# Moving six hi/lo weight-split steps of VectorE and ScalarE within the gated-DeltaNet layer of a hybrid decoder trunk

### What is the reference?

```python
def reference(x, ...):
    h = x
    for layer in range(DEPTH):              # 2
        h = h + 0.5 * swiglu_ffn(rms_norm(h, ffn1_norm[layer]), ffn1_w_gate_up[layer], ffn1_w_down[layer])
        hn = rms_norm(h, mix_norm[layer])
        if layer % N_MIXERS == 0:
            h = h + swa_sink_attention(hn, cos, sin, ...)
        else:
            h = h + gated_deltanet(hn, ...)
        h = h + 0.5 * swiglu_ffn(rms_norm(h, ffn2_norm[layer]), ffn2_w_gate_up[layer], ffn2_w_down[layer])
    return rms_norm(h, final_norm)

def gated_deltanet(h, w_in, conv_w, A_log, dt_bias, norm_w, w_out):
    proj = h @ w_in
    qkv, z, b, a = jnp.split(proj, ...)
    qkv = jax.nn.silu(causal_depthwise_conv4(qkv, conv_w))
    q, k, v = jnp.split(qkv, [GDN_QK_W, 2 * GDN_QK_W], axis=-1)
    q, k = l2_normalize(q) * (GDN_DK ** -0.5), l2_normalize(k)
    beta = jax.nn.sigmoid(b)
    g = -jnp.exp(A_log) * jax.nn.softplus(a + dt_bias)
    o = chunk_gated_delta_rule(q, k, v, g, beta)     # 8 heads of 128, unit-triangular solves
    o = o * lax.rsqrt(jnp.mean(o * o, axis=-1, keepdims=True) + NORM_EPS) * norm_w * jax.nn.silu(z)
    return o.reshape(B, S, GDN_V_W) @ w_out
```

### What does the change do?

It reorders splits, and adds or removes no arithmetic. With U = U_GDN:

- On ScalarE, at the end of each group, `split_hi(U+8g+11)` goes behind the two copies of the transposed head outputs (g_oT_hi).
- On VectorE, group 1: `split_lo(U+12)` goes ahead of the scaling and convolution of q; `split_lo(U+15)` goes from behind the A matrices to ahead of the scaling of v and of A; `split_lo(U+18)` goes from behind the levels of the triangular inverse to behind the gated head outputs.
- On VectorE, at the end of group 1, `o_lo(1)` goes behind `split_lo(U+18)` and `split_lo(U+19)`; it stood ahead of `split_lo(U+19)`.

```diff
@@ ScalarE
                 act.wait_ge(o_inv, g + 1)
                 act.activation(sc[:, 7], sc[:, 11], ACT.Sqrt).then_inc(o_root, 1)
-                split_hi(U_GDN + 8 * g + 11)
                 for t in range(TT):
                     act.wait_ge(g_fill, FILLS_G * g + FILL_O + t + 1)
                     act.activation(g_oT_hi[:, HG * g:HG * (g + 1), t * P:(t + 1) * P],
                                    bank[4 + t][:].rearrange("p (h n) -> p h n", h=HG),
                                    ACT.Copy).then_inc(o_hi_ready, 1)
+                split_hi(U_GDN + 8 * g + 11)
@@ VectorE
             for g in range(NG):
                 hs = slice(HG * g, HG * (g + 1))
+                if g:
+                    split_lo(U_GDN + 8 * g + 4)
                 conv_scale(g, 0)
                 conv(g, 0, not g)
                 if g:
-                    split_lo(U_GDN + 8 * g + 4)
                     o_lo(g - 1)
                     split_lo(U_GDN + 8 * g + 5)
...
                     z.then_inc(decay_diff, 1)
-                if g == 0:
-                    split_lo(U_GDN + 8 * g + 7)
+                split_lo(U_GDN + 8 * g + 7)
                 conv_scale(g, 2)
...
                     z.then_inc(A_ready, 1)
-                if g:
-                    split_lo(U_GDN + 8 * g + 7)
                 conv(g, 2)
...
-                if g == NG - 1:
-                    split_lo(U_GDN + 8 * g + 9)
-                split_lo(U_GDN + 8 * g + 10)
+                split_lo(U_GDN + 8 * g + (10 if g < NG - 1 else 9))
                 dve.wait_ge(O_psum, TT * g + 1)
...
                     z.then_inc(O_final, 1)
-                if g == NG - 1:
-                    o_lo(g)
-                split_lo(U_GDN + 8 * g + 11)
+                for n in range(11 if g < NG - 1 else 10, 12):
+                    split_lo(U_GDN + 8 * g + n)
+            o_lo(NG - 1)
             for d in range(OUT_UNITS - 2):
                 split_lo(U_GDN_OUT + d + RING)
             ffn(3, 1.0)
```

### Where does the old version spend its time?

One profiled execution on the slowest core, in us unless ns is written; L12 is line 12 of the kernel. 1 busy time (PEld: TensorE's weight loads), 2 busy tenths in 40 slices (PEclk: granted clock), 3 DMA queues, 4 the chain that ended last, 5 costly groups with the idle time before them and its releaser, 6 DMA issues.

```text
span 1034.6 us, 14364 instructions
## 1 busy us (share of the span) xinstructions
PE 1023.9 (99%) x5302; PEld 868.0 (84%) x5302; DVE 601.6 (58%) x845; ACT 526.9 (51%) x783; POOL 60.3 (6%) x120
## 2 busy tenths in 40 slices
PE   8999999999999999999999999999999999999997
PEld 7888888887888888888888888899999988888886
DVE  5645555576565554535645553688597665554643
ACT  7445443457464434436435443577567655434532
POOL 0000000110000000000000000414205100000000
PEclk9999999999999999999999999999999999999999
DMA  9765465343346565563665465343242347566521
GB/s 326 238 200 173 173 233 201 136 163 113 98 135 225 162 208 197 204 194 105 216 198 180 169 238 196 115 164 123 82 143 82 123 143 244 162 195 210 203 82 41
DMA packets 124302, 175.73 MB, mean 170 GB/s; under 512 B 7360, under 2 KB 97760, under 8 KB 124256
## 3 DMA queue, kind: packets, MB, share of 16 engines
q1 hardware_dynamic: 121552, 172.77, 50.1%
q10 hardware_dynamic: 2704, 2.33, 0.7%
HBM read 174.02 MB, written 1.06 MB: 169 GB/s over the span
## 4 chain that ended last, share of the span: by engine, by line
PE 97%; ACT 1%; DVE 1%; DMA 0%; issue 0%; ACTq 0%; DVEq 0%
PE bank L1642 29%; PE bank L1644 29%; PE bank L1643 29%; PE bank L2014 2%; PE bank L1706 2%; PE bank L2008 2%; PE bank L1917 1%; PE bank L1663 1%; PE bank L1852 1%; PE bank L1883 1%; PE bank L1782 1%; PE bank L2111 0%; DMA h_row<-in_ffn_norm 0%; DVE x_sb L1156 0%; PE bank L1851 0%
## 5 line engine op out<-in xcount | busy, mean ns | idle before, releaser
L1121 DVE TENSOR_TENSOR w_lo<-w_raw,w_hi 128x2048 fp32r<-128x2048 f32 x152 | 345.5, 2290 | 140.4 <-ACT w_hi L716 140.3
L716 ACT ACTIVATE w_hi<-w_raw 128x2048 fp32r<-128x2048 f32 x153 | 290.1, 1919 | 110.6 <-PE bank L1644 110.6
L1642 PE MATMUL bank<-w_hi,xT_hi 128*128 128x512 f32 x784 | 310.4, 396 | 1.4 <-DVE w_lo L1291 1.1
L1644 PE MATMUL bank<-w_hi,xT_lo 128*128 128x512 f32 x784 | 305.7, 390 | 0.0
L1643 PE MATMUL bank<-w_lo,xT_hi 128*128 128x512 f32 x784 | 305.2, 389 | 0.0
L1642 PEld LDWEIGHTS bank<-w_hi,xT_hi 128*128 128x128 f32 x784 | 147.2, 188 | 33.1 <-issue 2.4
L1644 PEld LDWEIGHTS bank<-w_hi,xT_lo 128*128 128x128 f32 x784 | 147.1, 188 | 31.0
L1643 PEld LDWEIGHTS bank<-w_lo,xT_hi 128*128 128x128 f32 x784 | 147.3, 188 | 29.8 <-issue 0.5
L769 ACT ACTIVATE silu_g<-bank,rstd 128x256 f32<-128x256 f32 x88 | 36.9, 471 | 247.0 <-PE bank L1644 247.0
L1642 PE MATMUL bank<-w_hi,hT_hi 128*128 128x512 f32 x352 | 138.3, 393 | 0.0
L1644 PE MATMUL bank<-w_hi,hT_lo 128*128 128x512 f32 x352 | 137.1, 390 | 0.0
(11 more groups left out here) (295 smaller groups left out, 983.4 us busy)
## 6 DMA issues: line engine op xcount, KB each, us to landing
w_raw<-in_ffn_w_gate_up SPq DMA_DIRECT2D x170, 512.0 KB, 4.8
w_raw<-in_ffn_w_down SPq DMA_DIRECT2D x88, 512.0 KB, 4.1
w_raw<-in_gdn_w_in SPq DMA_DIRECT2D x32, 512.0 KB, 4.4
w_raw<-in_attn_w_in SPq DMA_DIRECT2D x12, 512.0 KB, 4.1
w_raw<-in_attn_w_out SPq DMA_DIRECT2D x8, 512.0 KB, 3.7
w_raw<-in_gdn_w_out SPq DMA_DIRECT2D x8, 512.0 KB, 4.1
w_raw<-in_ffn_w_gate_up SPq DMA_DIRECT2D x12, 256.0 KB, 5.2
x_sb<-in_x SPq DMA_DIRECT2D x4, 256.0 KB, 4.6
```

What stands on the lines that cost most here:

```text
L716: act.activation(w_hi[u0 % RING][:], w_raw[u0 % RING][:], ACT.Copy).then_inc(hi_ready, 1)
L1121: dve.tensor_tensor(w_lo[u0 % RING][:], w_raw[u0 % RING][:], w_hi[u0 % RING][:].bitcast(F32), ALU.subtract).then_inc(split_ready, 1)
L1642: pe.matmul(out_ap, a[0], b[0], start=start, stop=False, **kw)
L1644: return pe.matmul(out_ap, a[1], b[0], start=False, stop=stop, **kw)
```

### How long did it take before?

| what | before |
|---|---|
| time, median of 3 | 1036.6 us (1036.34 to 1037.49) |
| the profiled execution | 1036.34 us, span 1034.6 us |
| TensorE busy | 1023.9 us (99%) |
| VectorE busy | 601.6 us (58%) |
| ScalarE busy | 526.9 us (51%) |
| granted TensorE clock | 0.999 |
| chain that ended last | PE 97%, ACT 1%, DVE 1% |
| HBM | 169 GB/s over the span |

### What did the forecast say?

TensorE was taken to bound the layer, busy nearly all the time at full clock. Two stalls were added, 1036.6 + 2.0 + 2.9 = 1041.5 us, stated as 1041.3 us, range 1039.0 to 1043.0.

### What happened to the run time?

Change in run time: +0.66%.

| what | before | after |
|---|---|---|
| time, median | 1036.49 us (6 runs, 1036.34 to 1037.49) | 1043.84 us (6 runs, 1042.61 to 1044.25) |
| profiled execution, its span | 1036.34 us, 1034.6 us | 1043.91 us, 1042.2 us |
| TensorE busy | 1023.9 us | 1027.7 us |
| VectorE busy | 601.6 us | 601.5 us |
| granted TensorE clock | 0.999 | 0.997 |

The change makes the kernel slower: the ratio is 1.0066, with an interval of 1.0053 to 1.0080. The other engines do the same work in the same time.

The account below looks back on a forecast made before the run.

Parts of the forecast that it names:

- TensorE bounds, and there is nothing to win: Whole layer: TensorE is busy 25.00 of 25 us in group 1, so only late arrivals beyond its slack matter.
- The first place: A of group 1: ends at about 788.5 instead of 785.3, wanted at 786.13, a stall of about 2.0 us.
- The second place: Head outputs of group 1: first half of their split ready at 833.3, wanted at about 830.4, a 2.9 us stall.
- The sum: Whole kernel: 1036.6 + 2.0 + 2.9 = 1041.5 us, stated as 1041.3 us.
- the first term: The stall at A of group 1, forecast at about 2.0 us.
- The 0.2 us taken off the sum: Stall at A of group 1: VectorE's gaps may absorb more of it, so 1041.3 us instead of 1041.5.

Follow-up runs that it names:

- this part of the change alone: Kernel before, with the rounding of unit 11 behind group 0's head-output copies and the splits of units 12 and 15 moved ahead: 1039.5 us, ratio 1.0028.
- this part alone: Kernel before, with group 1's rounding of unit 19 behind the head-output copies and splits of units 18 and 19 ahead of the head outputs' split: 1041.0 us, ratio 1.0044.

### Why the prediction had the direction and both places right, and left out the clock

The change cost 7.35 us (1036.49 to 1043.84 us); 4.7 had been forecast (1036.6 to 1041.3 us), with 1043.0 us as the upper bound. The main cause: in the second group of four heads the reordered weight splits make two things late for TensorE, which was busy 99% of the span before. The first is the work around A, the decayed products of k with k that VectorE builds and TensorE transposes; the second is the hi/lo split of the last head outputs. TensorE then stands still, 2.9 us lost in the first place and 3.0 in the second, and the second wait also halves its clock for a while, 1.5 to 1.7 us more.

- **TensorE bounds, and there is nothing to win.** Right. It had no wait over 0.25 us in this layer before, so every late arrival beyond the slack shows in full in the end time. With nothing but ScalarE's order put back the kernel took 1039.26 us: 4.6 of the 7.35 us came back, and VectorE's moves by themselves cost 2.7.
- **The first place: the late rounding of unit 11 and the splits moved ahead make A late, a stall of 2.0 us.** The mechanism was right and the size too small. VectorE's steps fell where they were chained: q scaled at 759.51 us for 759.4 forecast, A complete at 788.49 for 788.5. By A alone the stall would have been about 2.1 us (an estimate from the trace). But the transposes of A also overwrite two of the banks that matmuls write to, and from these ScalarE reads k to make its scaled copies k_dec and k_w; that condition was left out. k_w had 0.37 us of slack where the second half of A had 1.2 us (785.37 against 786.57), it moved by the same 3.1 us as A, and it ended at 789.32, after A. TensorE started at 789.47. The term was 2.9 us instead of 2.0; with this part of the change alone the kernel took 1039.5 us, 2.95 over before. With ScalarE's order put back, A was complete at 786.66 us and TensorE still waited for k_w until 787.64.
- **The second place: the split of the last head outputs, now behind the splits of units 18 and 19, makes the first output unit that uses them late by 2.9 us.** Right: it started 2.96 us later than the delay before it explains, after a wait of 2.80 us. With this part alone TensorE had the same wait of 2.80 us, and the kernel took 1041.0 us, 4.45 over before; its clock fell there too.
- **The sum had no term for the clock.** This is the step that failed: it took a wait of 2.9 us to cost 2.9 us, at a full clock throughout. In the trace the matmuls behind it start 0.43 us apart instead of 0.23, the granted clock is 0.50 (1.2 GHz) in the windows from 838 to 840 us and 1.00 from 841 us, and the next common point is 1.69 us later than the wait explains. With 24 dummy transposes in the time of the wait, and the data just as late, the clock stayed at 1.00 and the kernel took 1042.32 us, 1.5 less. With the first term at 2.9 us and no clock term the forecast sum would be 1042.4 us, inside the stated range; the clock takes the time out of it. The Trainium skill says, in "TensorE: Matmul & The Clock Gate", section "What's actually happening", that a block which monitors TensorE's recent activity gates its clock between full and half rate. By that rule the clock falls behind a long wait; the trace agrees, with 0.50 behind the 2.80 us wait.
- **The sum.** 2.86 + 2.96 + 1.69 us from the traces, and 0.10 us that was there before the layer's second group, are the 7.6 us between the two profiled executions. The two parts of the change, run alone, give 2.95 + 4.45 = 7.40 us. Of the 2.5 us by which 1041.3 was too low, 1.5 to 1.7 are the clock and 0.9 the first term. The 0.2 us taken off the sum, in case VectorE's gaps absorbed more, were not found: A came when it was chained to come.
- **What stays open.** Two of the changed kernel's executions took 1042.61 us, the others 1043.7 to 1044.25. The two delays without any clock term give 1042.3 us (1036.49 + 2.86 + 2.96), so in those two nearly all of the clock's cost seems to be absent; they were not profiled, and why the clock falls in some executions and not in others is open. ScalarE's moves without VectorE's were not run, and how VectorE's two moves ahead (units 12 and 15) share what is left of the first delay was not taken apart.

### What carries over to other kernels?

Where one engine is busy nearly all the time, a reordering of the others has next to nothing to win, and each moved step has to be checked against the moment at which the busy engine wants its result. Check it against every condition of the waiting instruction, the readers of the buffer that it overwrites as well as the producer of its operand: here the reader had 0.37 us of slack and set the delay of 2.9 us. A wait of TensorE can cost more than its length, since the matmuls behind it may run at half clock: here 1.5 to 1.7 us on top of a wait of 2.80 us.

### What did the runs show of the hardware?

- One wait of 2.80 us put TensorE's granted clock to 0.50, in the changed kernel and in the kernel with only its second delay; waits of 1.68 us (with ScalarE's order put back) and of 1.25 and 0.41 us close together left it at 1.00. In the changed kernel the clock fell 0.7 us behind the end of the wait, in the other it had fallen before the end. The half clock cost 1.69 us by the common points of the two traces, and 1.5 us by the run with TensorE kept busy (1043.84 - 1042.32).
- Transposes of a 128x128 float32 identity, 24 in 2.78 us, were enough to hold the clock at 1.00 across that time. The Trainium skill says, in "TensorE: Matmul & The Clock Gate", section "Part 4: PE-mode transpose", that the full clock does not engage for TensorE's transpose mode, which does not count as being busy in the way that matmuls do. Here the clock did not fall behind these; the profile lists them as matmuls and does not show whether that mode was on, and a transpose of another kind was not run.
